# A decoder layer with routed experts: longer weight runs and four loads in flight, filler matmuls in the router, and the last two experts added by one-hot matmuls

## The edit

The gate and up weights of an expert are laid on the partitions in another order, so that each partition takes four rows of DRAM in one run of 4 KB instead of four runs of 1 KB; the gathered rows are stored in the matching order. Four loads are in flight instead of two. TensorE runs matmuls whose result nobody reads while the router works on VectorE. The routing weights are turned into one weight per slot by 24 small matmuls, and the copy of an expert's result out of PSUM multiplies by it. The tables in DRAM are filled with zeros at the start. The table holds the first 14 experts and is added to the residual by GpSimd's accumulating DMAs, which start after expert 13; the results of the last two experts stay on the chip, and a matmul with a one-hot matrix of their slots adds them in. The final scaling is one VectorE operation for each block.

```diff
+BY_TABLE = NE - 2
...
-IN_FLIGHT = 2
+IN_FLIGHT = 4
...
+        over_dram = dram("over_dram", (2 * S, D), F32)
...
+        onehot = sb(ffn, "onehot", [P, 2, S], F32R)
...
         def hidden_use(r, i):
             return 3 * NE - 1 if is_last(r, i) else 3 * r + 4 + 12 * i
+        def holds_down(r, i, k):
+            return (r >= 1 and k in (4, 5)) or (is_last(r, i) and k >= 6)
+        def raw_piece(r, i, k):
+            m = pc_mod(r, k)
+            flat, h = mraw[m // 2 % MRAW], m % 2
+            if holds_down(r, i, k):
+                return flat[:, 1024 * h:1024 * h + 1024]
+            return flat.rearrange("p (j k n) -> p j k n", j=2, n=EH)[:, :, 2 * h:2 * h + 2, :]
+        def part_piece(part, r, i, k):
+            flat = part[:, pc_mod(r, k) % MSPLIT, :]
+            return flat if holds_down(r, i, k) else flat.rearrange("p (k j n) -> p j k n", k=2, j=2)
         def use_bank(n0):
             return tp_bank[n0 % 2]
...
             def gate_up(e, half, n):
-                dst = mraw[n].rearrange("p (k n) -> p k n", n=2 * EH)
+                dst = mraw[n].rearrange("p (j k n) -> p j k n", j=2, n=EH)
                 for j, w in enumerate((w_exp_gate, w_exp_up)):
-                    src = w[0, bass.ds(e, 1)].rearrange("a (k p) n -> p (a k) n", p=P)
-                    sp.dma_start(dst[:, :, EH * j:EH * j + EH], src[:, 4 * half:4 * half + 4, :]
-                                 ).then_inc(e_landed[n], 16)
+                    src = w[0, bass.ds(e, 1)].rearrange("a (p k) n -> p (a k) n", p=P)
+                    sp.dma_start(dst[:, j, :, :], src[:, 4 * half:4 * half + 4, :]).then_inc(e_landed[n], 16)
             def down(e, n):
...
-                    if l0 + 12 * first >= IN_FLIGHT:
-                        sp.wait_ge(e_landed[(l0 - IN_FLIGHT) % MRAW], 32 * ((l0 - IN_FLIGHT) // MRAW + 1) + 32 * i)
+                    ld = l0 + 12 * i - IN_FLIGHT
+                    if ld >= 0:
+                        sp.wait_ge(e_landed[ld % MRAW], 32 * (ld // MRAW + 1))
                     if k < 2:
                         gate_up(expert(r, i), k, l0 % MRAW)
                     else:
...
-            with sp.Fori(1, NE // 4 - 1) as i:
+            for i in range(1, NE // 4 - 1):
                 for r in range(1, 5):
                     load_round(r, i, 1)
...
-                if i < NB - 1:
-                    sp.wait_ge(fin_act, i + 1)
-                else:
-                    sp.wait_ge(fin_dve, 1)
+                sp.wait_ge(fin_dve, i + 1)
                 sp.dma_start(out_v[i], gained_rows(i)).then_inc(out_done, 16)
             sp.wait_ge(out_done, 16 * NB)
...
+            for table in (y_dram, over_dram):
+                for t in range(2 * NB):
+                    for half in range(2):
+                        pool.dma_start(table[t * P:t * P + P, 512 * half:512 * half + 512], zeros[:, :]
+                                       ).then_inc(filled, 16)
...
                     cs = slice(512 * half, 512 * half + 512)
-                    pool.tensor_tensor(h2[:, i, cs], x1[:, i, cs], gffn[:, cs], ALU.mult).then_inc(gained, 1)
+                    turned = h2[:, i, :].rearrange("p (k q) -> p q k", k=KC)[:, 64 * half:64 * half + 64, :]
+                    pool.tensor_tensor(turned, x1[:, i, cs].rearrange("p (q k) -> p q k", k=KC),
+                                       gffn[:, cs].rearrange("p (q k) -> p q k", k=KC), ALU.mult).then_inc(gained, 1)
             pool.wait_ge(ids_ready, 1)
             pool.wait_ge(h2_out, 16 * NB)
...
-                pool.indirect_dma_start(out=y_dram[:, :], out_offset=bass.IndirectOffsetOnAxis(ap=index, axis=0),
+            def scatter_rows(table, src, index, done):
+                pool.indirect_dma_start(out=table[:, :], out_offset=bass.IndirectOffsetOnAxis(ap=index, axis=0),
                                         in_=src, in_offset=None, bounds_check=2 * S - 1, oob_is_err=False
                                         ).then_inc(done, 16)
             def scatter_expert(e):
                 pool.wait_ge(y_done, e + 1)
-                scatter_rows(y_sb[:, e % 2, :], dst_i[:, e:e + 1], y_out[e % 2])
+                scatter_rows(y_dram, y_sb[:, e % 2, :], dst_i[:, e:e + 1], y_out[e % 2])
+            def add_table(table, i, c, done):
+                t0 = S * c + P * i
+                pool.dma_start(x1[:, i, :], table[t0:t0 + P, :], accum_op=ALU.add).then_inc(done, 16)
             for e in range(NE):
                 if e >= 2:
...
                 if e >= 4:
                     scatter_expert(e - 4)
-            for e in range(NE - 4, NE):
+            for e in range(NE - 4, BY_TABLE):
                 scatter_expert(e)
+            for par in range(2):
+                pool.wait_ge(y_out[par], 8 * BY_TABLE)
+            for i in range(NB):
+                add_table(y_dram, i, 0, first_in[i])
+            for i in range(NB):
+                pool.wait_ge(first_in[i], 16)
+                add_table(y_dram, i, 1, second_in[i])
             pool.wait_ge(ov_ready, 1)
             extra = pool.value_load(ovint[0:1, NOV:NOV + 1], min_val=0, max_val=NOV)
             with pool.If(extra > 0):
...
-                act.activation(m_hi[:, m % MSPLIT, :], mraw[m // 2 % MRAW][:, 1024 * (m % 2):1024 * (m % 2) + 1024],
-                               ACT.Copy).then_inc(e_hi, 1)
+                act.activation(part_piece(m_hi, r, i, k), raw_piece(r, i, k), ACT.Copy).then_inc(e_hi, 1)
...
                 for half in range(2):
-                    ins = act.activation(y_sb[:, r % 2, 512 * half:512 * half + 512], y_bank(r, half)[:, :], ACT.Copy)
+                    ins = act.activation(y_sb[:, r % 2, 512 * half:512 * half + 512], y_bank(r, half)[:, :], ACT.Copy,
+                                         scale=w)
                 ins.then_inc(y_done, 1)
+            def round_last(r):
+                act.wait_ge(e_used, 6 * NE if r == 3 else 24 * (NE // 4 - 1) + 6 * r + 10)
+                for half in range(2):
+                    act.activation(last_part(xT_hi, r, half), y_bank(r, half)[:, :], ACT.Copy,
+                                   scale=w_slot[:, 12 + r:13 + r]).then_inc(last_hi, 1)
             def store_rows(i):
...
                 if not is_last(r, i):
                     split_hi(r, i, 8)
-                store_y(r - 1, i)
+                if not is_last(r, i):
+                    store_y(r - 1, i)
             rounds(act, act_opening, act_round)
             hidden_hi(3, NE // 4 - 1)
-            store_y(3, NE // 4 - 1)
+            round_last(2)
+            round_last(3)
             act.wait_ge(ov_ready, 1)
             extra = act.value_load(ovint[0:1, NOV:NOV + 1], min_val=0, max_val=NOV)
...
-            def scale_rows(i):
-                act.wait_ge(last_root, i // 2 + 1)
-                act.wait_ge(fgain_pool, i + 1)
-                act.activation(gained_rows(i), gained_rows(i), ACT.Copy, scale=fstat[:, 3, i:i + 1]
-                               ).then_inc(fin_act, 1)
+                act.wait_ge(v_added, 32 * NB)
             for pair in range(2):
                 for i in (2 * pair, 2 * pair + 1):
-                    act.wait_ge(acc_done, 2 * i + 2)
+                    act.wait_ge(added, 2 * i + 2)
                     act.activation(h2[:, i, :], x1[:, i, :], ACT.Square, accum_out=fstat[:, 4, i:i + 1]
                                    ).then_inc(nsq_done, 1)
-                    if i == 2:
-                        scale_rows(0)
-                        scale_rows(1)
                 act.wait_ge(nvar_ready, pair + 1)
                 b = slice(2 * pair, 2 * pair + 2)
                 act.activation(fstat[:, 6, b], fstat[:, 5, b], ACT.Sqrt).then_inc(nstd_done, 1)
-            scale_rows(2)
...
             def split_lo(r, i, k):
                 m = pc_mod(r, k)
                 dve.wait_ge(e_hi, pc_no(r, i, k) + 1)
-                dve.tensor_tensor(m_lo[:, m % MSPLIT, :], mraw[m // 2 % MRAW][:, 1024 * (m % 2):1024 * (m % 2) + 1024],
-                                  m_hi[:, m % MSPLIT, :].bitcast(F32), ALU.subtract).then_inc(e_lo, 1)
+                dve.tensor_tensor(part_piece(m_lo, r, i, k), raw_piece(r, i, k), part_piece(m_hi, r, i, k).bitcast(F32),
+                                  ALU.subtract).then_inc(e_lo, 1)
...
+                link(dve.tensor_scalar(tok[:, :], bank[3][:, NE - 2:NE], float(EMPTY), None, ALU.add))
                 link(dve.tensor_reduce(gsum, each_group(gexp), AX_X, ALU.add))
                 link(dve.tensor_tensor(gkeys, gsel, m2, ALU.mult))
                 link(dve.tensor_reduce(m2sum, each_group(gkeys), AX_X, ALU.add))
                 link(dve.scalar_tensor_tensor(out=wden, in0=m2sum, scalar=1.0, in1=gsum, op0=ALU.add, op1=ALU.mult))
                 link(dve.reciprocal(w_a, wden))
                 link(dve.tensor_tensor(w_b, w_a, m2sum, ALU.mult))
+                w_ab = rw[:, 5:7, :].rearrange("p c i -> p (c i)")
```

(144 more changed lines are left out.)

18 lines of the change are left out of this document (4 added, 14 removed).

## What the kernel has to compute

```python
def _hier_moe(h, w_route_grp, b_route_grp, w_route_exp, b_route_exp, w_exp_gate, w_exp_up, w_exp_down):
    ...
    grp_weight = jax.nn.one_hot(jnp.argmax(grp_logits, axis=-1), N_GROUPS, dtype=jnp.float32) * grp_prob
    ...
    combine = grp_weight[:, :, None] * within
    out = jnp.zeros_like(xt)
    for g in range(N_GROUPS):
        e = slice(g * EXPERTS_PER_GROUP, (g + 1) * EXPERTS_PER_GROUP)
        a = jnp.einsum('td,edh->teh', xt, w_exp_gate[e])
        u = jnp.einsum('td,edh->teh', xt, w_exp_up[e])
        hid = (jax.nn.silu(a) * u * combine[:, g, :, None]).astype(xt.dtype)
        out = out + jnp.einsum('teh,ehd->td', hid, w_exp_down[e])
    return out.reshape(b, s, d)

def reference(...):
    for l in range(DEPTH):
        h = _rmsnorm(x, norm_mix_g[l])
        x = x + _token_mixers(h, ...)
        h = _rmsnorm(x, norm_ffn_g[l])
        x = x + _hier_moe(h, ...)
    return _rmsnorm(x, final_norm_g)
```

## The kernel as it stood

| | |
|---|---|
| time, median of 3 runs | 763.28 us (761.14 to 763.36) |
| profiled execution | 761.04 us, span 759.3 us |
| TensorE (PE) busy | 673.0 us, 89% |
| VectorE (DVE) busy | 424.0 us, 56% |
| ScalarE (ACT) busy | 362.2 us, 48% |
| GpSimd (POOL) busy | 110.0 us, 14% |
| chain that ended last | PE 70%, DMA 16%, DVE 7% |

### Its profile

One profiled execution on the slowest core, in us unless ns is written; L12 is line 12 of the kernel. 1 busy time (PEld: TensorE's weight loads), 2 busy tenths in 40 slices (PEclk: granted clock), 3 DMA queues, 4 the chain that ended last, 5 costly groups with the idle time before them and its releaser, 6 DMA issues.

```text
span 759.3 us, 10049 instructions
## 1 busy us (share of the span) xinstructions
PE 673.0 (89%) x3401; PEld 539.5 (71%) x3405; DVE 424.0 (56%) x852; ACT 362.2 (48%) x612; POOL 110.0 (14%) x120
## 2 busy tenths in 40 slices
PE   2999988999999999999999999999629999999800
PEld 1786866866878888887888788786328888888600
DVE  4513755732435565545544344541577999999736
ACT  5333554521334343433434222531528999998714
POOL 6300000000000000002210112240221222221112
PEclk9999999999899999999999999999959999999965
DMA  8432310053211130212203131447749999999662
GB/s 279 99 111 56 112 55 1 2 166 123 85 57 56 40 115 1 84 56 78 62 1 98 56 100 56 164 166 253 259 142 353 330 333 316 323 338 330 219 237 113
DMA packets 86356, 110.56 MB, mean 146 GB/s; under 512 B 10177, under 2 KB 72740, under 8 KB 86308
## 3 DMA queue, kind: packets, MB, share of 16 engines
q1 hardware_dynamic: 80960, 99.40, 39.4%
q0 software_dynamic: 4608, 8.40, 3.1%
q10 hardware_dynamic: 740, 2.15, 0.7%
HBM read 105.73 MB, written 12.58 MB: 156 GB/s over the span
## 4 chain that ended last, share of the span: by engine, by line
PE 70%; DMA 16%; DVE 7%; ACT 3%; issue 3%; SPq 1%; DVEq 0%; POOLq 0%; ACTq 0%
PE bank L1677 17%; PE bank L1679 16%; PE bank L1678 16%; PE bank L1810 5%; DMA raw_c<-in_w_exp_up 5%; DMA raw_a<-in_w_exp_up 4%; PE bank L1783 3%; PE bank L1798 3%; DMA raw_b<-in_w_exp_down 3%; PE bank L1890 2%; DMA raw<-in_w_exp_down 2%; DVE m_lo L1443 1%; DVE x L1643 1%; PE bank L1819 1%; DMA xm<-in_x 1%
## 5 line engine op out<-in xcount | busy, mean ns | idle before, releaser
L1677 PE MATMUL bank<-hT_hi,w_hi 128*128 128x512 f32 (+1 forms) x384 | 155.1, 404 | 0.7 <-DVE w_lo L1326 0.6
L1679 PE MATMUL bank<-hT_hi,w_lo 128*128 128x512 f32 (+1 forms) x384 | 151.1, 394 | 0.0
L1678 PE MATMUL bank<-hT_lo,w_hi 128*128 128x512 f32 (+1 forms) x384 | 150.9, 393 | 0.0
L1326 DVE TENSOR_TENSOR w_lo<-raw,w_hi 128x1024 fp32r<-128x1024 f32 (+2 forms) x68 | 81.3, 1196 | 121.7 <-ACT w_hi L974 121.5
L974 ACT ACTIVATE w_hi<-raw 128x1024 fp32r<-128x1024 f32 (+2 forms) x68 | 67.2, 989 | 44.8 <-PE bank L1679 37.5
L1677 PEld LDWEIGHTS bank<-hT_hi,w_hi 128*128 128x128 f32 (+1 forms) x384 | 72.2, 188 | 17.2 <-DVE w_lo L1326 1.0
L1679 PEld LDWEIGHTS bank<-hT_hi,w_lo 128*128 128x128 f32 (+1 forms) x384 | 72.1, 188 | 16.6
L1678 PEld LDWEIGHTS bank<-hT_lo,w_hi 128*128 128x128 f32 (+1 forms) x384 | 72.4, 188 | 14.8
L998 ACT ACTIVATE prob<-prob,negmax 128x128 f32<-128x128 f32 (+1 forms) x80 | 44.9, 561 | 68.1 <-DVE negmax L1285 67.7
L1285 DVE CUSTOM_DVE_ANT_0 prob<-bank,master 128x128 f32<-128x128 f32 (+1 forms) x80 | 39.1, 489 | 62.1 <-PE bank L1779 22.7
L788 POOL TENSOR_SCALAR master<-dist 128x512 f32<-128x512 f32 x10 | 14.9, 1494 | 329.9 <-DVE negmax L1285 329.9
(11 more groups left out here) (319 smaller groups left out, 1290.1 us busy)
## 6 DMA issues: line engine op xcount, KB each, us to landing
raw<-in_w_in SPq DMA_DIRECT2D x22, 1024.0 KB, 6.2
raw_c<-in_w_exp_down SPq DMA_DIRECT2D x10, 512.0 KB, 6.4
raw<-in_w_exp_gate SPq DMA_DIRECT2D x9, 512.0 KB, 5.1
raw<-in_w_exp_up SPq DMA_DIRECT2D x9, 512.0 KB, 6.6
raw<-in_cmp_w SPq DMA_DIRECT2D x4, 1024.0 KB, 5.4
raw<-in_w_out SPq DMA_DIRECT2D x4, 1024.0 KB, 5.0
raw_a<-in_w_exp_gate SPq DMA_DIRECT2D x8, 512.0 KB, 4.9
raw_a<-in_w_exp_up SPq DMA_DIRECT2D x8, 512.0 KB, 7.0
```

What stands on the lines that cost most here:

```text
L1326: dve.tensor_tensor(piece_split(w_lo, a), piece_raw(a), piece_split(w_hi, a).bitcast(F32), ALU.subtract).then_inc(lo_done, 1)
L1677: pe.matmul(out_, a_hi, b_hi, start=start, stop=False)
L1678: pe.matmul(out_, a_hi, b_lo, start=False, stop=False)
L1679: return pe.matmul(out_, a_lo, b_hi, start=False, stop=stop)
```

## On the chip

Faster: a run takes 1.4% less time than it did.

The changed kernel takes 751.0 us (median of 4 runs, 748.53 to 751.96), the kernel before 762.21 us beside it: a ratio of 0.986, 95% interval 0.9837 to 0.9884, or 9 to 12 us less. The ratios and their intervals here are estimates of their own and differ by up to 0.15% from the quotients of the medians. The profiled execution took 748.53 us with a span of 746.8 us.

The account below looks back on a forecast made before the run. It took TensorE to bound the middle of the experts, and the scatter, its waits and the reading back to fill much of the tail. Savings of 1 + 2 + 9 = 12 us turn 763.28 into 751 us, between 739 and 760.

Parts of the forecast that it names:

- the start of the experts: First matmuls after the router: filler regains 3 us lost to TensorE's lower clock, less 2 us added work: 1 us saved.
- the expert stage: Experts' middle gains nothing; at 700 to 720 us, where TensorE idles 2.3 us, cheaper transfers return 2 us.
- the tail: Last expert's first evacuation to span's end: 37.4 us before, 28 us predicted after, 9 us saved.
- The step that named the accumulating transfers: In the tail: 24 us if the table transfers are done by then; 4 us added for their possible delay.
- The half speed: Accumulating table transfers at half the plain reads' speed would hold the sum up by about 8 us; half of that counted.
- The case against: Accumulating transfers at a quarter of plain speed, one queue taking all eight: tail ends later, about 768 us; slower given 0.07.

## Afterwards

### Why the prediction was right in its sum, and where its steps missed

**The main cause.** The table in DRAM is read back while TensorE still works on the last two experts. Before, the reading began after the last expert's scatter (at 727.7 us, 5.8 us behind that expert's evacuation, the copy of its result out of PSUM). Now the transfers start at 711.0 us, 6.4 us ahead of that evacuation (717.4 us), because the last two experts never go through the table. From that evacuation to the end the kernel took 37.39 us before and takes 29.44 us now. With all 16 experts sent through the table, and everything else of the change kept, that tail was 37.17 us again, and the kernel took 758.0 us in place of 751.0. With the new tail but the old loads and no filler it took 754.0 us beside 761.74 for the kernel before.

**The time.** The forecast was 751 us within 739 to 760, and 751.0 us was measured. The sum was 1 for the start of the experts, 2 for the expert stage and 9 for the tail, 12 us. The traces give 1.2 + 0.8 + 8.0 = 10.0 us from the end of the router on, and the runs 9 to 12 us (11.2 between the medians). The agreement to the microsecond is luck: the terms were missed in ways that cancelled.

**The tail, predicted 28 us, measured 29.4.** The step that named the accumulating transfers as the thing that could hold the sum up was right, but two sizes in it were off, on opposite sides. The prediction gave matmuls, additions, variance, scaling and store 24 us and the transfers 4 us more. With the transfers taken out the tail is 20.2 us, and with them it is 29.4, so they hold it up by 9.2 us. The prediction had their speed at half that of plain reads as one of two cases, with 8 us for it, and then counted half of that. The half speed was the true case (204 GB/s against 363). Of the 24 us, the passes, one-hot matmuls and additions, priced at 9, took 8.8 us with the transfers taken out; the finishing work was sized too long, some 15 us for variance to store, against 738.7 - 727.3 = 11.4 us from the end of the last addition. So the tail came out near 28 because 3.8 us too much and 5.2 us too little almost cancelled. The case against, a quarter of the plain speed, did not occur. Part of what follows the transfers is a matter of order: 12.7 us follow the last landing, since VectorE adds all four blocks before the variance of the first two, and with all 16 experts by the table, where there is nothing to add, 8.3 us follow it. Another order with the additions kept was not tried.

**The expert stage, predicted 2 us, 0.8 in the trace.** The prediction read TensorE's 2.3 us of idle time between 700 and 720 us as loads that had used up their lead. At most the 0.55 us between 705 and 710 was that. The larger part is one gap of 1.74 us between the last expert's hidden transposes and its down product. TensorE and ScalarE in the kernel before:

```profile
718.88 0.47 PE L1677 MATMUL bank<-m_hi,hidT_hi 128*128 128x512 f32 x1 [1.74 <-issue]
```

```profile
716.95 1.08 ACT L1081 ACTIVATE y_sb<-bank 128x512 f32<-128x512 f32 x2 [1.30 <-PE bank L1679]
717.92 0.39 ACT L1067 ACTIVATE hidT_hi<-bank 128x256 fp32r<-128x256 f32 x1
```

It outlasted the loads: the last weights were split by 717.57. ScalarE copied the expert before out of PSUM (from 716.95) ahead of splitting the hidden rows (717.92), which the down product needs. The kernel before with the new loads alone still had this gap of 1.74 us. In the changed kernel, where ScalarE splits the hidden rows ahead of that copy, it is 0.98 us, and it is 0.98 us too with the old loads put back; so the 0.76 us come from the order on ScalarE and not from the loads.

Against it, building the one-hot matrices on VectorE near 690 us seems to cost something: TensorE stands idle for 0.45 us up to 689.82 there, and with all experts through the table, where they are not built, the expert stretch was 140.70 us against 141.76.

**What the loads are worth.** The prediction said that longer runs and more loads in flight buy nothing in the middle of the experts. This holds for the profiled execution of the kernel before, where TensorE was busy for all of every stretch from 580 to 700 us. It does not hold for every execution. With the old loads and no filler in the changed kernel, the profiled execution moved as little as 306 GB/s, ScalarE waited for loads, and the experts took 2.9 us longer; it was the slowest of seven. The new loads by themselves, in the kernel before, took the time from 761.74 to 759.17 us, a ratio of 0.9952 (0.2 to 0.8% less, 1.5 to 5.8 us). With the old loads put back alone the changed kernel took 755.04 us in place of 751.0, though the trace of its shortest execution shows the expert stretch no longer than with the new ones (141.73 us). So the term of 2 us lies in the measured interval, though it was derived from a gap that had another cause. The Trainium skill, in the page "DMA: Bandwidth & Descriptors", section "Why small descriptors are slow (HBM only)", says that each packet carries a fixed overhead. The profiles agree in direction: 64052 packets in place of 86356, and 345 to 374 GB/s in place of 310 to 329 between 600 and 680 us. How much of the gain is due to run length and how much to the number in flight was not tried.

**The start, predicted 1 us, 1.2 in the trace.** The term was made of 3 us from the filler less 2 us for the weight products and VectorE's extra steps, and both pieces look too large: with those products but no filler the start took 20.39 and 21.41 us in two kernels, about what the kernel before took (20.83), and with the filler 18.71 to 21.28 us in four, 1.1 us less in the mean. The scatter is as large as that, so the size stays open. The filler keeps the first transposes at the higher granted clock, 2.4 GHz (1.04 to 1.09 us for eight, against 1.97 us at the lower one, 1.2 GHz), but it does not fix how many matmuls behind them run slow: with filler six, six, twelve and none in four kernels, without it twelve in three and six in one. Between filler and first expert TensorE still waits for the gathered rows (1.06 us) and their split (1.67 us). The Trainium skill, in the page "TensorE: Matmul & The Clock Gate", section "What's actually happening", says that the number of slow matmuls varies from run to run of one kernel. The counts here vary as well, from none to twelve among four kernels with the same filler, but each kernel was profiled once, so no run here shows it for one kernel. Without the filler the kernel took 753.46 us, with an interval that overlaps that of the change.

**Luck in the single trace.** Of the 12.5 us between the two profiled spans, 2.5 lie ahead of the end of the router, where the chain that sets the time holds nothing of the change in either trace. Taken as a gain of the change, they would have hidden that the terms add up to 10.

### What to carry to other kernels

Where a kernel ends by reading back what it has just written, let the last pieces bypass the round trip, so that the reading of the rest starts while the last pieces are still computed: the early start was the gain here, and the same accumulating reading with a late start gave 0.2 us. An early start with plain reads, which move the table faster, was not tried. Before idle time is charged to slow loads, look at what its engine waited for in that very gap; here it was a copy queued ahead of the needed operation on ScalarE. And compare traces from the last mark that the change cannot move, since what lies ahead of it can differ by several microseconds between executions.

### What the runs showed of the hardware

Accumulating transfers from DRAM into SBUF moved at a little over half the rate of plain reads, with the DMA engines busy all the time in both. First the plain reading of the table in the kernel before, then the accumulating transfers with all experts by the table, where nothing else used the DMA engines (length, PE, PEld, DVE, ACT, POOL, PEclk, DMA share, GB/s):

```profile
729.00:740.00 11.00, 0.00 (x0) 0.00 (x0) 6.32 (x4) 1.15 (x2) 2.34 (x1) 0.50 0.97 363
```

```profile
729.00:744.00 15.00, 0.00 (x0) 0.00 (x0) 0.00 (x0) 1.15 (x2) 5.00 (x6) 0.50 1.05 204
```

That is 363 GB/s at a share of 0.97 against 204 GB/s at 1.05: the engines' time for the same bytes nearly doubles. As the engines show no idle time, a further queue should not help; none was tried. From the first issue to the last byte the same 4 MB took 13.1 us read plainly (727.7 to 740.8), and from the first issue to the last landing 23.1 us added, in the changed kernel (711.0 to 734.1) beside TensorE's last matmuls and in the kernel of the second row (726.8 to 749.9) with TensorE idle.
